# A scan loop's running sums come by transfers in place of matmuls, and two of eight samples' state updates go from VectorE to GpSimd

## The chip, the cores and the metric

One NeuronCore of a Trainium2 chip runs the whole program, which is all float32. The metric is the device time of one execution in microseconds. Three executions of the kernel before took 1654.61 to 1655.48 us, with a median of 1655.18 us.

## The reference

One inference step of a two-layer trunk, for one prompt of 256 tokens and 8 samples of one token each, with width 1024. Layer 0 mixes tokens with a Mamba-2 mixer, layer 1 with windowed attention; each is followed by a mixture of experts. The change lies in the scan of layer 0. It has 32 heads of 64 channels, a state of 128 per channel, 4 groups of heads, and chunks of 128 tokens:

```python
cs = jnp.cumsum(dt * a.reshape(G, E), axis=2)
seg = cs[:, :, :, None] - cs[:, :, None, :]
decay = jnp.exp(jnp.where(causal, seg, -jnp.inf))
cb = jnp.einsum('bcign,bcjgn->bcijg', cm, bm)
y_diag = jnp.einsum('bcijg,bcijge,bcjgep->bcigep', cb, decay, xdt)
...
y_off = jnp.einsum('bcign,bcige,bcgepn->bcigep', cm, jnp.exp(cs), h_in)
```

For the samples the recurrence is a single step: the state h (8 samples x 32 heads x 64 x 128) becomes exp(dt a) h + dt x B, and y is the sum of h C over the 128 states.

## The kernel before

The engines run in parallel, each through its own list of instructions, and meet at semaphores. No scheduler takes part: the order is written out by hand for each engine.

The scan loop has 16 turns (`XT_TILES`). A turn t handles 128 channels, which are two heads, for both chunks of the prompt and for all samples. The first 12 of 24 tiles of the input projection (`conv_tile`) are made ahead of the loop, and the other 12 inside it, one per turn; so turns 0 to 11 of TensorE are longer than turns 12 to 15.

In turn t TensorE does `conv_tile(12 + t)` while there is one, then `cs_rows(t + 1)`, `x_rows(t + 1)` (transposes), `z_tile(t + 1)` (the gate's projection) and `scan_products(t)`. `cs_rows` makes the running sums cs of the next two heads in all 128 partitions of bank 2 with four matmuls, whose left operand is one column of `dA_tok` repeated 128 times. In `scan_products` two more matmuls of the same kind make the sums of the second chunk, 64 partitions per head, and then come the products with the scores.

ScalarE turns the sums into decays (`decays`: four Relu with a bias, one Exp over 512 columns), takes the Exp of the second chunk's sums for the states (in `decay_and_state`, tile `Et`), copies projections out of PSUM (`z_copy`, `raw_copy`), and makes dt x B for the eight samples (`outer_products`, tile `outer`, eight instructions of 128x128).

VectorE in turn t does, in this order: `finish(t - 1)` (four instructions that add up y and the state of the prompt), `scores(t)` (512 columns), `decode(t - 1)` (the samples: eight instructions h = exp(dt a) h + outer, one for each sample; then one multiplication by C over 1024 columns and one sum over the states), `x_steps(t + 1)`, `convolve(12 + t)` (four instructions of 288 columns), `gate(t - 1)`, and in every other turn `sample_steps`.

GpSimd (POOL in the profile) copies a few columns, issues the transfers of states and results on its own DMA queue, spreads B and C of a group of heads over the partitions by a transfer from DRAM that reads the same rows 128 times (`spread`), and adds up the squares of the gated output (`squares`, one instruction of 128x264 in a turn). SyncE issues the weight loads and the loads of the samples' states.

Two names that recur: `link(...)` waits for the instruction before it on the same engine; `h_n`, `s_csb`, `s_cbv` and `q_st` are semaphores.

Of the kernel before, what the change touches and what calls it, by code (L numbers as in the profile page):

```python
# [5 lines left out]
ALU = mybir.AluOpType  # L6
# [34 lines left out]
ZBUF = 4  # L41

# [41 lines left out]
def bass_hybrid_step(nc, a, outs):  # L84
# [6 lines left out]
    with ExitStack() as ctx:  # L91
# [83 lines left out]
        sqsum = m(T)  # L175
        seg = m(2, 512)
# [151 lines left out]
        s_csb = sem("cs_broadcast")  # L328
# [13 lines left out]
        s_cbv = sem("decode_rows_stored")  # L342
# [74 lines left out]
        h_n = sem("last_probs_divided")  # L417
        q_st = sem("sample_queries_stored")

        bc_rows = nc.dram_tensor("sample_b_c", [2, SG, NS, N], F32).ap()  # L420
# [212 lines left out]
        def _(pool):  # L633
# [53 lines left out]

            def old_columns(i):
# [16 lines left out]
            for i in range(PRE):  # L705
                old_columns(i + 1)
                new_columns(i)
                if i == 7:
                    new_rows(0)
                elif i == 10:  # L710
                    new_rows(1)
            pool.wait_ge(s_cbp, 2)
# [3 lines left out]
            pool.wait_ge(s_cbv, 32)  # L716
# [9 lines left out]

            for t in range(XT_TILES + 1):
# [3 lines left out]
                if t == 13:  # L731
                    pool.wait_ge(s_rst, CT)
                    router_weights(0)
                if t >= 1:
                    if u % TPG == TPG - 1 and g + 1 < SG:
# [7 lines left out]
                if t >= 1:  # L743
                    pool.wait_ge(s_h, u + 1)
                    pool.dma_start(ssm_s[0, :, 2 * u:2 * u + 2].rearrange("b h p n -> (h p) b n"),
# [76 lines left out]
            for g in range(NGRP):  # L822
# [9 lines left out]
                if g == NGRP - 1:  # L832
                    pool.wait_ge(q_st, 16 * NGRP)
# [4 lines left out]
                else:  # L838
                    pool.wait_ge(q_st, 16 * (g + 1))
# [21 lines left out]
        def _(pe):  # L861
# [337 lines left out]
            def sums_over_tokens():  # L1199
                pe.wait_ge(s_tkv, 2)  # L1200
                for c in range(2):
# [3 lines left out]
                                   start=True, stop=True)  # L1205
                mm.then_inc(s_tk, 1)
# [44 lines left out]
            def z_tile(t):  # L1251
# [3 lines left out]
                if t:  # L1255
                    pe.wait_ge(s_zc, t)
# [1455 lines left out]
```

## Time and profile before

| | us |
|---|---|
| median of three executions | 1655.18 |
| the profiled execution, its own time | 1654.21 |
| its span in the profile | 1652.2 |
| turns of the scan on VectorE (first `finish` to last `gate`) | 89.2 to 250.5 |
| VectorE busy between 101.2 and 251.6 | 143.7 of 150.4 |
| TensorE busy there | 141.8 of 150.4 |
| GpSimd busy there | 46.6 of 150.4 |

The share of a busy engine over the whole span says little here: the expert layers fill most of it. What the change is worth is to be read in the stretch from 77 to 252 us, from what waits for what.

### The profile page before, as it was taken

Reading aid. Unit: us, or ns where it says so; the run is one execution under the profiler, and the core shown is the slowest. Engines: PE = TensorE matmul, PEld = TensorE weight load, DVE = VectorE, ACT = ScalarE, POOL = GpSimd, SP = SyncE. Lnnn points to the kernel's source line nnn. Section 1 sums busy time; section 2 is a strip of 40 time slices with the busy share of each in tenths; the row PEclk is TensorE's granted clock in tenths of the full one; section 3 lists DMA queues with packets and bytes.
Section 4 is the critical chain, followed back from the end, with each engine's and each line's share of the span. In section 5 each row is a group of like instructions: output and inputs, shape, how many; then the busy total and the mean of one; then the engine's idle time right before and its main releaser. Section 6 shows DMA issues by size and latency. Waiting matters only on the chain.

```text
span 1652.2 us, 21552 instructions
## 1 busy us (share of the span) xinstructions
PE 1618.3 (98%) x8117; PEld 952.5 (58%) x8117; DVE 621.6 (38%) x1355; ACT 440.7 (27%) x1153; POOL 132.1 (8%) x278
## 2 busy tenths in 40 slices
PE   9999989999999999999999999999999999999997
PEld 7888877653444344344877888877653444344342
DVE  4689993321322222124023554553421322222123
ACT  3477772211111111112143142232311111111112
POOL 1212231100000000001001202220000000000000
PEclk9999999999999999999999999999999999999999
DMA  9657677499999999999434947687599999999995
GB/s 342 201 173 220 217 214 291 153 403 403 427 428 424 428 428 425 428 425 399 166 140 154 335 176 240 184 266 293 199 401 404 428 428 424 429 428 425 428 426 223
DMA packets 106277, 538.02 MB, mean 326 GB/s; under 512 B 8508, under 2 KB 33284, under 8 KB 77234
## 3 DMA queue, kind: packets, MB, share of 16 engines
q1 hardware_dynamic: 90518, 485.20, 72.9%
q0 software_dynamic: 15360, 51.30, 9.7%
q8 instruction: 57, 0.93, 0.2%
q10 hardware_dynamic: 316, 0.37, 0.1%
q14 instruction: 26, 0.21, 0.0%
HBM read 520.61 MB, written 16.42 MB: 325 GB/s over the span
## 4 chain that ended last, share of the span: by engine, by line
PE 79%; DVE 12%; DMA 4%; ACT 3%; issue 2%; SPq 0%; DVEq 0%; ACTq 0%
PE bank L1028 25%; PE bank L1408 14%; PE bank L1040 13%; PE bank L1011 5%; PE bank L1034 4%; PE bank L863 4%; PE bank L1309 3%; DMA ring<-in_moe_w_gate_up 3%; DVE arena L2444 2%; PE bank L1337 2%; PE bank L1637 2%; DVE arena L2291 2%; PE bank L1054 1%; DVE arena L2452 1%; DVE arena L2453 1%
## 5 line engine op out<-in xcount | busy, mean ns | idle before, releaser
L1028 PE MATMUL bank<-ring,arena 128*64 128x512 f32 x1520 | 335.7, 592 | 1.7 <-DMA ring<-in_moe_w_gate_up 1.7
L1408 PE MATMUL bank<-hT,ring 128*128 128x264 f32 x1152 | 269.4, 389 | 0.2
L1408 PEld LDWEIGHTS bank<-hT,ring 128*128 128x128 f32 x1152 | 214.4, 190 | 41.2 <-issue 3.9
L1028 PEld LDWEIGHTS bank<-ring,arena 128*64 128x64 f32 x1520 | 111.7, 137 | 213.2 <-issue 212.9
L2291 DVE TENSOR_TENSOR arena<-arena,bank 128x512 f32<-128x512 f32 x32 | 34.3, 1072 | 387.9 <-ACT arena L1759 387.9
L1040 PE MATMUL bank<-ring,arena 128*64 128x512 f32 x768 | 170.1, 595 | 1.6 <-DVE arena L2212 1.6
L1034 PE MATMUL bank<-arena 128*128 128x512 f32 x256 | 126.9, 618 | 1.6 <-ACT arena L1769 1.6
L1759 ACT ACTIVATE arena<-bank 128x512 f32<-128x512 f32 x32 | 19.1, 597 | 386.9 <-PE bank L1028 386.9
L2238 DVE SCALAR_TENSOR_TENSOR arena<-arena 128x1024 f32<-128x1024 f32 x32 | 41.1, 1285 | 213.2 <-ACT arena L1769 213.2
L1028 PE MATMUL bank<-arena 128*64 128x512 f32 x512 | 112.6, 592 | 0.0
L1040 PEld LDWEIGHTS bank<-ring,arena 128*64 128x64 f32 x768 | 53.8, 137 | 101.8 <-issue 99.7
L2233 DVE TENSOR_TENSOR X<-X,bank 128x512 f32<-128x512 f32 x128 | 85.0, 683 | 24.8 <-PE bank L1034 24.7
L863 PEld LDWEIGHTS bank<-ident,arena 128*128 128x128 f32 (+5 forms) x529 | 63.0, 145 | 53.3 <-DVE arena L2291 26.3
L1309 PE MATMUL bank<-hT,ring 128*128 128x264 f32 x384 | 90.7, 393 | 0.6 <-DMA ring<-in_ssm_in_proj 0.6
L1011 PE MATMUL bank<-arena 128*128 128x224 f32 x448 | 87.1, 353 | 0.0
L863 PE MATMUL bank<-ident,arena 128*128 128x128 f32 (+5 forms) x529 | 82.9, 272 | 3.5 <-ACT arena L1984 1.0
L1011 PEld LDWEIGHTS bank<-arena 128*128 128x128 f32 x448 | 83.7, 190 | 0.0
L1034 PEld LDWEIGHTS bank<-arena 128*128 128x128 f32 x256 | 43.2, 188 | 65.4 <-issue 49.4
L1309 PEld LDWEIGHTS bank<-hT,ring 128*128 128x128 f32 x384 | 72.8, 193 | 13.1 <-DMA ring<-in_ssm_in_proj 0.7
L1028 PEld LDWEIGHTS bank<-arena 128*64 128x64 f32 x512 | 37.7, 137 | 72.2 <-issue 72.2
L1767 ACT ACTIVATE arena<-bank 128x512 f32<-128x512 f32 x32 | 19.1, 597 | 204.4 <-PE bank L1040 204.4
L1936 ACT ACTIVATE arena<-bank 128x264 f32<-128x264 f32 x72 | 27.6, 384 | 156.9 <-PE bank L1408 156.9
(348 smaller groups left out, 1739.7 us busy)
## 6 DMA issues: line engine op xcount, KB each, us to landing
ring<-in_moe_w_gate_up SPq DMA_DIRECT2D x78, 2048.0 KB, 18.1
ring<-in_moe_w_down SPq DMA_DIRECT2D x48, 2048.0 KB, 23.0
arena<-in_moe_w_gate_up SPq DMA_DIRECT2D x32, 2048.0 KB, 18.2
ring<-in_attn_qkv SPq DMA_DIRECT2D x18, 2048.0 KB, 11.6
ring<-in_moe_w_gate_up SPq DMA_DIRECT2D x34, 1024.0 KB, 17.1
arena<-in_moe_w_down SPq DMA_DIRECT2D x32, 1024.0 KB, 21.0
ring<-in_ssm_in_proj SPq DMA_DIRECT2D x10, 2048.0 KB, 14.1
out<-arena POOLq DMA_DIRECT2D x24, 512.0 KB, 4.6
```

Of the source, the lines that this page charges most:

```text
L863: return pe.transpose(out, in_, ident[0:in_.shape[0], 0:in_.shape[0]])
L1011: mm = pe.matmul(bank[4 + i % 2][:, c * 4 * FREE:(c + 1) * 4 * FREE], xn_e[:, t, d * P:(d + 1) * P], Pm[:, t, :, :].rearrange("p e s -> p ...
L1028: mm = pe.matmul(bank[j][e * SLOTS:(e + 1) * SLOTS, :], Xg[:, 4 * half + k, 2 * (p % 2) + e, :], gate_rows(2 * half + e, p, k, first)[:, j ...
L1034: pe.matmul(bank[6 + j % 2][:, :], CmT[:, (j // 2) * P:(j // 2 + 1) * P], ysl[:, j % 2, :], start=True, stop=True).then_inc(s.sc, 1)
L1040: mm = pe.matmul(bank[2 + q][e * SLOTS:(e + 1) * SLOTS, :], actT[:, k, e * SLOTS:(e + 1) * SLOTS], weights(4 + e, p)[:, k, q * 512:(q + 1) ...
L1309: mm = pe.matmul(b[:, 0:T], wv[:, k, (i % 4) * P:(i % 4 + 1) * P], hT[:, k, :], start=(n == 0), stop=(n == DT - 1))
L1337: mm = pe.matmul(bank[OUT_BANK[0][d]][:, 0:T], wv[:, k, (d % 2) * P:(d % 2 + 1) * P], conv_out[:, k, :], start=(k == 0), stop=(k == XT_TIL ...
L1408: mm = pe.matmul(bank[i % 2][:, 0:T], wv[:, k, (i % 4) * P:(i % 4 + 1) * P], hT[:, k, :], start=(n == 0), stop=(n == DT - 1))
L1637: mm = pe.matmul(bank[d % 2][:, 0:T], wv[:, k, (d % 4) * P:(d % 4 + 1) * P], yT[:, k, :], start=(k == 0), stop=(k == DT - 1))
L2233: v.tensor_tensor(xs, xs, bank[6 + j % 2][:, :], ALU.add).then_inc(done, 1)
L2238: v.scalar_tensor_tensor(out=acc_s[:, :, :], in0=ysl[:, :, :], scalar=wcol[:, bass.ds(n, 1)], in1=acc_s[:, :, :], op0=ALU.mult, op1=ALU.ad ...
L2291: v.tensor_tensor(act_r[:, :].rearrange("s (k p) -> s k p", k=4), sg[:, :].rearrange("s (p k) -> s k p", k=4), bank[1][:, :].rearrange("s ...
```

## The change

It does two things.

The running sums. Ahead of the loop two more matmuls make all 32 heads' sums in rows (32 partitions x 256 tokens, in a free part of bank 5); VectorE copies them into `sums`, which uses the place of `sqsum`; GpSimd stores them to DRAM (`store_sums`). From there GpSimd spreads the two heads of a turn over 128 partitions, 2 KB each, into `seg` (`spread_sums`), about a turn ahead of their use. `cs_rows` and the two matmuls in `scan_products` go. ScalarE reads `seg` in SBUF, takes both halves of `Et` in two instructions of 64 partitions ahead of the Relus, and overwrites `seg`. Bank 2, which is now free, becomes the second buffer of `z_tile`. VectorE's `finish` waits for TensorE's products directly, and no longer for an Exp that came behind them.

The samples. VectorE updates samples 0 to 5 (`OWN = 6`); samples 6 and 7 are updated and multiplied by C on GpSimd, in three instructions of 128x256 (`last_samples`). VectorE's sum over the states waits for the third of them.

```diff
+            def store_sums():
+
+                pool.wait_ge(s_tkv, 3)
+                pool.dma_start(sum_rows, sums).then_inc(s_cbv, 16)
+
+            def spread_sums(t):
+
+                if t < 2:
+                    pool.wait_ge(s_cbv, 16)
+                else:
+                    pool.wait_ge(s_yp, t - 1)
+                rows = sum_rows[2 * t:2 * t + 2].rearrange("h i -> (h i)").unsqueeze(0).to_broadcast([P, 2 * TP])
+                pool.dma_start(seg[:, t % 2, :], rows).then_inc((s_csb, q_st)[t % 2], 16)
...
+            def last_samples(t):
+
+                st = st_in[:, t % STATES, :, :]
+                pool.wait_ge(s_stl[t % STATES], 16 * (t // STATES + 1))
+                pool.wait_ge(s_op, t + 1)
+                two = st[:, OWN:NS, :]
+                link(pool.tensor_tensor(two, two, dAe[:, t, OWN:NS].unsqueeze(2).to_broadcast([P, NS - OWN, N]), ALU.mult))
+                pool.tensor_tensor(two, two, outer[:, OWN:NS, :], ALU.add).then_inc(h_n, 1)
+                pool.wait_ge(h_n, 2 * t + 1)
+                pool.wait_ge(s_cbc, 16 * (t // TPG + 1))
...
+                pool.tensor_tensor(st_y[:, OWN:NS, :], two, Cb[:, OWN:NS, :], ALU.mult).then_inc(h_n, 1)
...
-            def cs_rows(t):
-
-                pe.wait_ge(s_tkv, 5)
-                if t:
-                    pe.wait_ge(s_achain, 1 + 4 * t)
-                for c in range(2):
-                    for h in range(2):
-                        mm = pe.matmul(bank[2][:, (2 * c + h) * P:(2 * c + h + 1) * P],
-                                       dA_tok[:, c, 2 * t + h:2 * t + h + 1].to_broadcast([P, P]), upper[:, :],
-                                       start=True, stop=True)
-                mm.then_inc(s_csb, 1)
...
-                if t:
-                    pe.wait_ge(s_zc, t)
+                if t >= 2:
+                    pe.wait_ge(s_zc, t - 1)
...
-                for h in range(2):
-                    pe.matmul(yb[h * HD:(h + 1) * HD, 3 * P:4 * P],
-                              dA_tok[:, 1, 2 * t + h:2 * t + h + 1].to_broadcast([P, HD]),
-                              upper[:, :], start=True, stop=True)
...
             def decays(t):
-                act.wait_ge(s_csb, t + 1)
+                act.wait_ge((s_csb, q_st)[t % 2], 16 * (t // 2 + 1))
                 if t >= 2:
-                    act.wait_ge(s_yp, t - 1)
+                    act.wait_ge(s_So, t - 1)
+                    act.wait_ge(s_y, t - 1)
+                for h in range(2):
+                    r = slice(h * HD, (h + 1) * HD)
+                    act.activation(Et[r, t % 2, :], seg[r, t % 2, (2 * h + 1) * P:(2 * h + 2) * P], ACT.Exp).then_inc(s_E, 1)
...
                 if t >= 1:
                     act.wait_ge(s_h, t)
+                    act.wait_ge(h_n, 2 * t - 1)
...
             def finish(t):
 
-                v.wait_ge(s_E, t + 1)
+                v.wait_ge(s_yp, t + 1)
+                v.wait_ge(s_E, 2 * t + 2)
...
-                for b in range(NS):
+                for b in range(OWN):
                     ins = v.scalar_tensor_tensor(out=st[:, b, :], in0=st[:, b, :], scalar=dAe[:, t, b:b + 1],
                                                  in1=outer[:, b, :], op0=ALU.mult, op1=ALU.add)
...
-                link(v.tensor_tensor(st_y[:, :, :], st, Cb[:, :, :], ALU.mult))
+                link(v.tensor_tensor(st_y[:, 0:OWN, :], st[:, 0:OWN, :], Cb[:, 0:OWN, :], ALU.mult))
+                v.wait_ge(h_n, 2 * t + 2)
                 v.tensor_reduce(ysum[:, 0:NS], st_y[:, :, :], AX, ALU.add).then_inc(s_ys, 1)
```

On VectorE, one turn of the loop before, from `finish` (the first four rows) through `scores` and the samples to the first row of `x_steps`; the names in brackets are the semaphores that a row waits for:

```order
L2430 TENSOR_TENSOR arena<-bank,arena 128x128 [waits offset_decay]
L2431 SCALAR_TENSOR_TENSOR arena<-arena,bank 128x256
L2433 TENSOR_TENSOR arena<-arena 128x128 [waits vector_step]
L2436 SCALAR_TENSOR_TENSOR arena<-bank,arena 128x128 [waits state_copied]
L2423 TENSOR_TENSOR arena<-arena 128x512 [waits cb_masked,decays_then_first_halves_landed]
L2444 SCALAR_TENSOR_TENSOR arena<-arena 128x128 [waits decode_outer,decode_state_then_first_halves_landed0]
L2444 SCALAR_TENSOR_TENSOR arena<-arena 128x128 x7
L2452 TENSOR_TENSOR arena<-arena 128x1024 [waits decode_c_landed,decode_state_new]
L2453 TENSOR_REDUCE arena<-arena 128x8 [waits vector_step]
```

The same place in the changed kernel:

```order
L2459 TENSOR_TENSOR arena<-bank,arena 128x128 [waits offset_decay,scan_products]
L2460 SCALAR_TENSOR_TENSOR arena<-arena,bank 128x256
L2462 TENSOR_TENSOR arena<-arena 128x128 [waits vector_step]
L2465 SCALAR_TENSOR_TENSOR arena<-bank,arena 128x128 [waits state_copied]
L2451 TENSOR_TENSOR arena<-arena 128x512 [waits cb_masked,decays_then_first_halves_landed]
L2473 SCALAR_TENSOR_TENSOR arena<-arena 128x128 [waits decode_outer,decode_state_then_first_halves_landed0]
L2473 SCALAR_TENSOR_TENSOR arena<-arena 128x128 x5
L2481 TENSOR_TENSOR arena<-arena 128x768 [waits decode_c_landed,decode_state_new]
L2483 TENSOR_REDUCE arena<-arena 128x8 [waits pool_samples_done_then_last_probs_divided,vector_step]
```

Two of eight sample instructions have gone, the multiplication has 768 columns in place of 1024, and the sum behind it has a new wait.

On GpSimd, one turn before: `squares` stands between the issues of the two state stores:

```order
L695 COPY arena<-arena 128x8x3 [waits convolved]
L739 DMA out<-arena 128x128 [waits state_ready]
L725 TENSOR_TENSOR arena<-arena 128x264 [waits gated_squares_summed,gated_squares]
L745 DMA out<-arena 128x8x128 [waits decode_state_new]
L701 COPY arena<-arena 128x3 [waits raw_ready]
```

The same turn now:

```order
L712 COPY arena<-arena 128x8x3 [waits convolved]
L703 DMA arena<-scan_sums 128x512 [waits scan_products]
L753 TENSOR_TENSOR arena<-arena 128x256 [waits decode_outer,decode_state_then_first_halves_landed0]
L754 TENSOR_TENSOR arena<-arena 128x256 [waits pool_step]
L762 TENSOR_TENSOR arena<-arena 128x256 [waits decode_rows_summed,decode_c_landed,pool_samples_done_then_last_probs_divided]
L779 DMA out<-arena 128x128 [waits state_ready]
L745 TENSOR_TENSOR arena<-arena 128x264 [waits gated_squares_summed,gated_squares]
L786 DMA out<-arena 128x8x128 [waits pool_samples_done_then_last_probs_divided,decode_state_new]
L718 COPY arena<-arena 128x3 [waits raw_ready]
```

A transfer's issue and three two-input instructions have come in ahead of the first store; the first of the three waits for ScalarE's outer products (`decode_outer`).

## Rows read from the trace of the kernel before

**Rows 1.** The page, part 1: busy time and share of an engine.

```profile
PE 1618.3 (98%) x8117; PEld 952.5 (58%) x8117; DVE 621.6 (38%) x1355; ACT 440.7 (27%) x1153; POOL 132.1 (8%) x278
```

**Rows 2.** The chain that ended last, 76 to 104 us: start, duration, what.

```profile
91.48 0.89 PE bank L1227 x8
...
97.15 1.41 ACT arena L1807 x5
...
103.06 0.04 DVE arena L2423
```

**Rows 3.** Windows of single turns: length, busy time of each engine, granted clock.

```profile
core 0: us, PE busy (x) PEld busy (x) DVE busy (x) ACT busy (x) POOL busy (x), PEclk, DMA share, GB/s
...
112.39:122.76 10.37, 10.17 (x62) 8.30 (x60) 10.06 (x26) 9.46 (x26) 3.40 (x7) 1.00 1.09 366
...
207.58:216.40 8.82, 6.29 (x42) 4.87 (x40) 8.61 (x20) 5.04 (x19) 3.36 (x5) 1.00 0.46 132
216.40:225.42 9.02, 8.31 (x44) 6.62 (x44) 8.81 (x22) 8.93 (x23) 5.98 (x8) 0.81 0.97 196
```

**Rows 4.** Timeline of VectorE, one turn: start, duration, line, operation, sizes.

```profile
112.39 0.28 DVE L2430 TENSOR_TENSOR arena<-bank,arena 128x128 f32<-128x128 f32 x1
...
114.16 2.18 DVE L2444 SCALAR_TENSOR_TENSOR arena<-arena 128x128 f32<-128x128 f32 x8
116.38 1.65 DVE L2452 TENSOR_TENSOR arena<-arena 128x1024 f32<-128x1024 f32 x1
118.07 1.22 DVE L2453 TENSOR_REDUCE arena<-arena 128x8 f32<-128x1024 f32 x1
...
120.05 0.42 DVE L2416 TENSOR_TENSOR arena<-arena 128x256 f32<-128x256 f32 x1
120.39 0.36 DVE L2369 TENSOR_SCALAR arena<-arena,cwcol 128x288 f32<-128x288 f32 x1
120.79 1.63 DVE L2372 SCALAR_TENSOR_TENSOR arena<-arena,cwcol 128x288 f32<-128x288 f32 x3
...
122.76 0.28 DVE L2430 TENSOR_TENSOR arena<-bank,arena 128x128 f32<-128x128 f32 x1
```

**Rows 5.** Groups of VectorE and of GpSimd, 101.2 to 250.5 us: busy, mean ns.

```profile
L2444 DVE SCALAR_TENSOR_TENSOR arena<-arena 128x128 f32<-128x128 f32 x120 | 40.8, 409 | 0.0
L2452 DVE TENSOR_TENSOR arena<-arena 128x1024 f32<-128x1024 f32 x15 | 19.8, 1321 | 0.5
...
L2423 DVE TENSOR_TENSOR arena<-arena 128x512 f32<-128x512 f32 x14 | 9.5, 681 | 0.6 <-ACT arena L1798 0.6
...
L725 POOL TENSOR_TENSOR arena<-arena 128x264 f32<-128x264 f32 x15 | 11.5, 766 | 5.6 <-ACT arena L1812 5.5
```

**Rows 6.** Line 2444 alone, with its shortest, median and longest instruction in ns.

```profile
L2444 DVE SCALAR_TENSOR_TENSOR arena<-arena x128: 335/342/1362, 91.7 to 246.9; 128x128 f32<-128x128 f32 x128
```

**Rows 7.** Timeline, 124 to 128 us: VectorE beside GpSimd's `squares`.

```profile
124.54 1.25 DVE L2444 SCALAR_TENSOR_TENSOR arena<-arena 128x128 f32<-128x128 f32 x1
...
124.87 0.76 POOL L725 TENSOR_TENSOR arena<-arena 128x264 f32<-128x264 f32 x1
...
127.66 1.22 DVE L2452 TENSOR_TENSOR arena<-arena 128x1024 f32<-128x1024 f32 x1
```

**Rows 8.** Timeline of ScalarE, one turn's outer products, and GpSimd's `squares` there.

```profile
116.06 0.89 POOL L725 TENSOR_TENSOR arena<-arena 128x264 f32<-128x264 f32 x1 [1.57 <-ACT arena L1812]
...
117.65 2.43 ACT L1807 ACTIVATE arena<-arena 128x128 f32<-128x128 f32 x8
```

**Rows 9.** DMA issues: KB each, median us from issue to landing.

```profile
arena<-sample_b_c POOLq DMA_DIRECT2D x8, 512.0 KB, 4.9
```

**Rows 10.** The chain that ended last, 236 to 253 us.

```profile
241.29 1.28 ACT L1837
...
250.09 0.45 DVE arena L2461
```

**Rows 11.** Timeline of VectorE, `finish(15)`: in brackets the idle time before it and its releaser.

```profile
242.89 0.29 DVE L2430 TENSOR_TENSOR arena<-bank,arena 128x128 f32<-128x128 f32 x1 [0.93 <-ACT arena L1837]
```

More of the change, by code:

```diff
@@ L41 @@
 ZBUF = 4
+OWN = 6
 AH = 16
@@ L175, in bass_hybrid_step @@
         sqsum = m(T)
+        sums = sqsum[0:SH, 0:TP]
         seg = m(2, 512)
@@ L327, in bass_hybrid_step @@
         s_cbm = sem("cb_masked")
-        s_csb = sem("cs_broadcast")
+        s_csb = sem("scan_sums_landed")
         s_bl = sem("decode_b_landed")
@@ L416, in bass_hybrid_step @@
         y_cp = sem("own_channels_copied")
-        h_n = sem("last_probs_divided")
-        q_st = sem("sample_queries_stored")
+        h_n = sem("pool_samples_done_then_last_probs_divided")
+        q_st = sem("scan_sums_landed_then_sample_queries_stored")
+        sum_rows = nc.dram_tensor("scan_sums", [SH, TP], F32).ap()
         bc_rows = nc.dram_tensor("sample_b_c", [2, SG, NS, N], F32).ap()
@@ L710, in _ @@
                 elif i == 10:
+                    store_sums()
                     new_rows(1)
+            spread_sums(0)
+            spread_sums(1)
             pool.wait_ge(s_cbp, 2)
@@ L725, in squares @@
                 pool.tensor_tensor(sqsum[:, :], sqsum[:, :], zT[:, t % ZBUF, :], ALU.add).then_inc(s_sq, 1)
+            def last_samples(t):
[7 more added lines that the diff above has]
+                pool.wait_ge(s_cbc, 16 * (t // TPG + 1))
+                if t:
+                    pool.wait_ge(s_ys, t)
+                else:
+                    for i in range(2):
+                        pool.wait_ge(s_nst[i], 32)
+                pool.tensor_tensor(st_y[:, OWN:NS, :], two, Cb[:, OWN:NS, :], ALU.mult).then_inc(h_n, 1)
             for t in range(XT_TILES + 1):
@@ L733, in _ @@
                     router_weights(0)
+                if 1 <= t < XT_TILES - 1:
+                    spread_sums(t + 1)
                 if t >= 1:
+                    last_samples(u)
                     if u % TPG == TPG - 1 and g + 1 < SG:
@@ L838, in _ @@
                 else:
-                    pool.wait_ge(q_st, 16 * (g + 1))
+                    pool.wait_ge(q_st, 16 * (DT + g + 1))
                     if g == 1:
@@ L1205, in sums_over_tokens @@
                                    start=True, stop=True)
+                    mm = pe.matmul(bank[5][0:SH, 2 * P + c * P:3 * P + c * P], dA_tok[:, c, :], upper[:, :],
+                                   start=True, stop=True)
                 mm.then_inc(s_tk, 1)
@@ L1279, in scan_products @@
                                   xdt[:, t % 2, c, h * HD:(h + 1) * HD],
-                                  seg[:, t % 2, (2 * c + h) * P:(2 * c + h + 1) * P], start=True, stop=True)
+                                  seg[:, t % 2, (2 * h + c) * P:(2 * h + c + 1) * P], start=True, stop=True)
                 pe.matmul(yb[:, 2 * P:3 * P], xw[:, t % 2, 0, :], cbm[:, g % 2, 2, :],
@@ L1343, in _ @@
             cb_products(0)
-            cs_rows(0)
             pe.wait_ge(s_raw, 2 * PRE)
@@ L1353, in _ @@
                 if t + 1 < XT_TILES:
-                    cs_rows(t + 1)
                     x_rows(t + 1)
@@ L1473, in turn_both @@
                 else:
-                    pe.wait_ge(h_n, t + 1)
+                    pe.wait_ge(h_n, 2 * XT_TILES + t + 1)
                 if n == DT:
@@ L1830, in gain, with state_copy @@
                 act.activation(conv_out[:, t, :], conv_out[:, t, :], ACT.Copy, scale=gssm[:, t:t + 1]).then_inc(s_gn, 1)
-            def decay_and_state(t):
-                act.wait_ge(s_yp, t + 1)
-                if t >= 2:
-                    act.wait_ge(s_So, t - 1)
-                    act.wait_ge(s_y, t - 1)
-                act.activation(Et[:, t % 2, :], bank[4 + t % 2][:, 3 * P:4 * P], ACT.Exp).then_inc(s_E, 1)
+            def state_copy(t):
                 act.wait_ge(s_Sp, t + 1)
@@ L1883, in _ @@
                 if t >= 1:
-                    decay_and_state(t - 1)
+                    state_copy(t - 1)
                 if t == XT_TILES:
```

24 lines of the change are left out of this document (14 added, 10 removed).

## The prediction

> **What bounds the kernel now.** The page's first part gives TensorE 98% and VectorE 38% [rows 1], but that is an average in which the expert layers weigh most, so I went to the chain of waits around the scan. Up to 97 us it lies on TensorE: `cs_rows`, projections, `cs_rows` [rows 2]. At 97.15 it passes to ScalarE's outer products and decays, and at 103.06 to VectorE's `scores` [rows 2]. From there it stays on VectorE until the last gate at 250.09 [rows 10]. The windows of single turns say the same: in 112.39 to 122.76 VectorE is busy 10.06 of 10.37 us [rows 3]. What is left of it is gaps of some hundredths between instructions; nobody makes it wait. TensorE has about as much to do (10.17 us in that turn), but is released by VectorE's scores. In turns without a `conv_tile` it has 6.29 us of work in 8.82 [rows 3]. So a turn lasts what VectorE's list lasts: the change is worth what it does to that list, times the turns.
>
> **What it takes from VectorE.** Eight sample instructions take 2.18 us from first start to last end [rows 4]; one alone is 0.342 [rows 6], so they follow each other every (2.18 - 0.34) / 7 = 0.263 us, and two fewer save 0.53. The multiplication by C takes 1.22 us for 1024 columns [rows 7], and the one of `scores` 0.68 for 512 [rows 5]: 1.06 ns a column, so 256 fewer save 0.27. Together 0.80 us a turn. It counts from `decode(1)`, the first one in the stretch where VectorE is the bound, to `decode(15)`: 15 x 0.80 = 12.0 us.
>
> **What it takes from TensorE.** `cs_rows` is 0.89 us [rows 2], and 16 of them go, with 32 smaller matmuls. Once VectorE sets the turns this is worth nothing; TensorE then waits a little longer for the scores. It counts only ahead of 97 us, where three `cs_rows` stand in the chain: at most 2.7 us. ScalarE's own sequence behind it keeps its length (outer products, table load, decays, and one more small Exp), and GpSimd's first update comes in there, so I take 1.7 us, with bounds 0 and 2.7.
>
> At the other end, `finish(15)` waited for a table load of 1.28 us and an Exp, from 241.29 on [rows 10]. It no longer waits for that Exp, because `Et` is made a turn earlier: 0.9 us, the idle time that VectorE had there [rows 11].
>
> **The transfers.** A spread of 256 KB replaces each `cs_rows`. The nearest row is the spread of B or C, 512 KB: 4.9 us from issue to landing [rows 9]. Its issue waits for products that are made about one turn (10.4 us [rows 3]) ahead of the decays that need it, and GpSimd comes to it within 2 us. So it is hidden behind VectorE's turn with some 3 us to spare; without that cover it would cost what it is late, once a turn. The new store and wait ahead of the loop are hidden behind the projections that TensorE still has to make before `scan_products(0)`.
>
> **What it adds for VectorE.** GpSimd's three new instructions are not free neighbours. Before, one instruction of that kind (`squares`, 128x264) runs in each turn, and each time VectorE pays. At 124.54 a sample instruction takes 1.25 us in place of 0.34 while `squares` runs for 0.76 beside it [rows 6, 7]: 0.91 lost. At 116.38 the multiplication by C takes 1.65 in place of 1.22, with `squares` running from 116.06 for 0.89 [rows 4, 7, 8]: 0.43 lost. Over 15 turns, the 120 sample instructions have a mean of 409 ns against an undisturbed 342, which is 8.0 us, and the 15 multiplications 1321 against 1224, which is 1.5 us; 1.22 is that of the undisturbed one [rows 5 to 7]. That is 9.5 us for 15 `squares`: 0.63 us lost per GpSimd instruction of 0.77.
>
> Where will the three fall? The first waits for the outer products. In the turn shown these end at 117.65 + 2.43 = 120.08 [rows 8], which is when VectorE is in `x_steps` (120.05), with `convolve` (120.39 and three from 120.79) and the gate behind it, up to 122.76 [rows 4]. Nearly all of that reads two operands from SBUF, as the sample instructions do. With the C product in a row behind them the three need about 2.3 us, and that stretch is 2.7 us long. So I take the mean of the rows for each: 3 x 0.63 = 1.9 us a turn. Bounds are 0 (an instruction beside it that doesn't mind) and 0.91 each, 2.7 a turn. GpSimd's updates of turns 2 to 15 fall in the bound stretch: 14 x 1.9 = 26.5 us, with bounds 0 and 38.
>
> [...]
>
> **The new waits** should cost nothing. The sum over the states (L2453) waits for GpSimd's third instruction, which ends near the next turn's start, over 5 us before the sum (118.07 against a start at 112.39 [rows 4]); behind it on VectorE stand `x_steps`, `convolve` and the gate, so whatever it were late would lengthen the turn by as much. ScalarE's outer products wait for GpSimd's addition of the turn before, long done. On GpSimd the three are queued ahead of the store of states, whose landing frees a buffer that is loaded two turns ahead; and, once in four turns, ahead of the spread of B, which comes about 3 us later and loses most of its lead over the outer products. ScalarE is busy 9.46 of 10.37 us in its fuller turns, and 5.04 of 8.82 in an emptier one [rows 3]; a turn that grows leaves it more room.
>
> **The sum.** 1654.2 (the profiled execution) - 12.0 - 1.7 - 0.9 + 26.5 = 1666.1 us. The profiled execution is 1.0 below the median of the runs, so on their scale 1667. Behind the scan nothing takes the difference back: the products that follow start when the last gate is done, and the expert layers' first weights are loaded by then.
>
> **The rivals.**
> First, the holds are shorter than the mean. Walking the turn with holds of 0.75 us that touch two-operand instructions only: the first finds `x_steps`' first half, which reads PSUM, and delays the second half by 0.34; the second runs partly beside `convolve`'s first instruction, which has one operand of that kind (0.36 long), and delays the next by 0.35; the third delays in full, say 0.7. That is 1.4 a turn, 14 x 1.4 = 19.6, and gives 1660. [...] Against it stands the row with 0.91.
>
> Second, on the other side: GpSimd gives way. If its instructions wait for gaps in VectorE's list, instead of VectorE for them, the cost per instruction is small and the 0.80 saved stays. The price decides at (12.0 + 1.7 + 0.9) / 42 = 0.35 us per instruction: below that the kernel is faster. With 0.15 each it is 1655.2 - 14.6 + 6.3 = 1647. For it speaks that GpSimd has time, being busy only 3.4 us of a turn [rows 3]; against it, that a `squares` cost VectorE 0.63 on average.
>
> Third, TensorE becomes the bound. It loses work and waits longer, and after the turn in which it was busy 6.29 of 8.82 us its granted clock was 0.81 in the next, where it was at the lower level (1.2 GHz) for part of the turn [rows 3]. Now turns 0 to 11 leave it about 9.1 of some 11.5 us (10.17 less 0.89 and the small pair), and 12 to 15 about 5.2 of 10 (6.29 less the same). With the clock low for a part of each, a turn could cost TensorE 2 us more, just what it has to spare; if it costs 1 us beyond that in 10 turns, with the holds at their mean, the time is 1677. The same time comes out when each hold costs the full 0.91: 1655.2 - 14.6 + 38 = 1679.
>
> **The chances.** The forecast (about 1663 to 1672) 0.45; shorter holds (1658.5 to 1662) 0.17; the third rival, with full holds (over 1672), 0.14; GpSimd gives way 0.14 (1642 to 1652); and 0.10 for a price per instruction near the 0.35 at which nothing changes. A measurement here tells differences from 0.2% on, 3.3 us. So slower 0.74, same 0.11, faster 0.15. The range from 1651 to 1680 leaves out most of the rival on the other side and little above.
>
> **What would show it.** In the changed trace `cs_rows` is gone and no decays wait for a landing; six sample instructions and 768 columns on VectorE; three GpSimd instructions of about 0.75 us per turn, right behind the outer products; beside them `x_steps`' second half, `convolve` and the gate longer than before, by 1.9 us together; a turn of VectorE of about 11.5 us with no wait in it. I am wrong if those stay at their lengths, if VectorE waits for TensorE, ScalarE or a transfer, or if the sum over the states waits for GpSimd.

## The result and the profile after

The changed kernel took 1658.34 us (median of 12 runs, 1653.66 to 1659.76), the kernel before 1654.02 in the same series (12 runs, 1651.47 to 1656.68). The ratio is 1.0023, 95% interval 1.0015 to 1.003: slower by 0.23%, some 4 us. I had said 1667, 12 us slower. The direction was right, the size nearly three times too large.

The page of the changed kernel and its windows of single turns, from one `finish` to the next, with the columns of [rows 1, 3]; turn t runs from `finish(t - 1)` to `finish(t)`:

```profile
PE 1601.9 (97%) x7929; PEld 933.7 (56%) x7929; DVE 623.5 (38%) x1324; ACT 449.3 (27%) x1168; POOL 177.5 (11%) x343
```

```profile
112.12:122.86 10.74, 9.37 (x51) 7.49 (x50) 10.43 (x23) 9.74 (x29) 6.15 (x11) 1.00 0.89 291
211.40:219.43 8.03, 6.03 (x24) 4.94 (x25) 7.82 (x18) 4.68 (x16) 3.06 (x5) 0.57 0.55 178
219.43:230.30 10.87, 7.64 (x42) 5.78 (x40) 8.16 (x19) 9.38 (x23) 10.66 (x14) 0.95 0.81 162
230.30:239.74 9.44, 6.33 (x25) 5.14 (x25) 8.18 (x19) 7.56 (x24) 5.46 (x9) 0.52 0.62 177
```

The first is as announced: VectorE busy 10.43 of 10.74 us, nothing to wait for, but the turn is 10.74 and not 11.5. The next two answer to the last two of [rows 3]: turn 12 became shorter (8.03 for 8.82), turn 13 longer (10.87 for 9.02), and there VectorE is busy only 8.16 us while GpSimd is busy 10.66. That is no hold but a wait.

VectorE's groups, 101 to 255 us (busy, mean ns, idle before and its releaser):

```profile
L2473 DVE SCALAR_TENSOR_TENSOR arena<-arena 128x128 f32<-128x128 f32 x90 | 34.4, 446 | 0.0
L2399 DVE SCALAR_TENSOR_TENSOR arena<-arena,cwcol 128x288 f32<-128x288 f32 x30 | 20.4, 681 | 1.1
L2483 DVE TENSOR_REDUCE arena<-arena 128x8 f32<-128x1024 f32 x15 | 18.3, 1220 | 2.7 <-POOL arena L762 2.2
...
L2396 DVE TENSOR_SCALAR arena<-arena,cwcol 128x288 f32<-128x288 f32 x10 | 8.0, 802 | 0.0
...
L2444 DVE TENSOR_TENSOR arena<-arena 128x256 f32<-128x256 f32 x13 | 7.3, 559 | 0.4
...
L2442 DVE TENSOR_TENSOR arena<-bank,arena 128x256 f32<-128x256 f32 x13 | 5.5, 424 | 0.4
```

`convolve`'s three with two inputs have a mean of 681 ns (519 in the kernel before), its first 802 (0.36 in [rows 4]), the second half of `x_steps` 559 (0.42). Per turn that is 3 x 0.162 + 0.44 + 0.135 = 1.06 us. The reading out of PSUM (L2442, 424) and the sum (1220) are never held. The sum waited once for GpSimd, 2.2 us. How the three run side by side shows in a timeline of one turn:

```profile
108.01 0.42 DVE L2442 TENSOR_TENSOR arena<-bank,arena 128x256 f32<-128x256 f32 x1
...
108.15 0.61 POOL L753 TENSOR_TENSOR arena<-arena 128x256 f32<-128x256 f32 x1 [0.50 <-ACT arena L1839]
108.47 0.57 DVE L2444 TENSOR_TENSOR arena<-arena 128x256 f32<-128x256 f32 x1
...
108.84 0.79 POOL L754 TENSOR_TENSOR arena<-arena 128x256 f32<-128x256 f32 x1
108.96 0.83 DVE L2396 TENSOR_SCALAR arena<-arena,cwcol 128x288 f32<-128x288 f32 x1
109.71 0.73 POOL L762 TENSOR_TENSOR arena<-arena 128x256 f32<-128x256 f32 x1
109.83 2.03 DVE L2399 SCALAR_TENSOR_TENSOR arena<-arena,cwcol 128x288 f32<-128x288 f32 x3
```

The two engines take turns. VectorE's three instructions end 0.15, 0.47 and 0.4 us later than their undisturbed 0.42, 0.36 and 1.63 would; 1.0 in all. The chain that ended last shows the rest:

```profile
219.15 0.91 POOL arena L647
220.06 1.34 POOL arena L650 x2
...
224.13 1.00 POOL arena L753
225.22 0.73 POOL arena L754
...
232.61 0.70 DVE arena L2451
...
233.44 1.12 PE bank L1305 x8
...
236.14 7.49 PE bank L1364 x26
...
245.08 13.80 PE bank L1364 x62
258.88 0.45 PE bank L1397 x2
```

GpSimd issues the router's weight loads (L647, L650) from 219.15 to 223.5 and only then comes to its samples; the outer products and decays of the next turn are late by it, so `scores(14)` too (232.61). From there the chain does not go back to VectorE, as it did before [rows 10]: it stays on TensorE, which has `scan_products(14)`, 26 matmuls, `scan_products(15)` and 62 matmuls to do, up to the sum of squares (L1397). That takes 24.6 us before (227.50 to 252.13, with 1.2 us of waiting for `scores(15)` in it) and 25.3 now (233.44 to 258.72, without a wait but partly at the lower clock). At full clock and with no wait it is 22.4, as e7 shows below. So `scores(14)` and `scores(15)` set the end of the scan, each with TensorE's work behind it, and what VectorE saves behind them is lost. Where the 6.6 us went that separate the two profiled executions at this point:

| stretch | before | after | difference |
|---|---|---|---|
| start to `finish(1)` | 101.20 | 101.10 | -0.1 |
| ten turns with `conv_tile` | 106.38 | 110.30 | +3.9 |
| turn 12 | 8.82 | 8.03 | -0.8 |
| turn 13, router's loads | 9.02 | 10.87 | +1.9 |
| `finish(13)` to the products of 14 | 2.08 | 3.14 | +1.1 |
| TensorE from there to L1397 | 24.63 | 25.28 | +0.6 |

### The profile page after: what moved, and what is told of

It reads as the page before. It is cut to its first block, busy times and chain, and to the rows that moved or that the text cites. A ratio compares the mean times of both kernels' runs of the same rounds, so it can differ in the third digit from the quotient of the medians.

```text
span 1654.3 us, 21280 instructions
## 1 busy us (share of the span) xinstructions
PE 1601.9 (97%) x7929; PEld 933.7 (56%) x7929; DVE 623.5 (38%) x1324; ACT 449.3 (27%) x1168; POOL 177.5 (11%) x343
## 4 chain that ended last, share of the span: by engine, by line
PE 79%; DVE 11%; DMA 5%; ACT 3%; issue 2%; POOL 1%; SPq 0%; DVEq 0%; ACTq 0%; POOLq 0%
PE bank L1069 25%; PE bank L1433 14%; PE bank L1081 13%; PE bank L1052 5%; PE bank L1075 4%; PE bank L904 4%; PE bank L1364 4%; DMA ring<-in_moe_w_gate_up 3%; PE bank L1336 3%; PE bank L1662 2%; DVE arena L2473 2%; DVE arena L2318 2%; DVE arena L2399 1%; PE bank L1095 1%; DVE arena L2483 1%
```

## What varies behind the scan

The spans differ by only 2.1 us (1652.2 and 1654.3). The chain of before, then of after, at the first gather of expert rows of each layer (32 matmuls on TensorE):

```profile
309.27 5.45 PE bank L1054 x32
...
1178.90 6.04 PE bank L1054 x32
```

```profile
315.85 3.83 PE bank L1095 x32
...
1183.21 3.83 PE bank L1095 x32
```

The windows over these give a granted clock of 0.69 and 0.59 before, 1.00 after: 3.8 us of the difference come from here. The same choice recurs in every kernel (3.8, or 5.4 to 6.9). A third place is a load of an expert's weights near 1560 us, for which TensorE waited 0.6 to 1.0 us in most executions and 2.7 in some, with the lower clock behind the longer wait. Two profiles of the same text (e12 and e17 below), line L1068 in each:

```profile
1557.62 7.09 PE L1068 MATMUL bank<-ring,arena 128*64 128x512 f32 x32 [0.72 <-DMA ring<-in_moe_w_gate_up]
```

```profile
1560.06 8.78 PE L1068 MATMUL bank<-ring,arena 128*64 128x512 f32 x32 [2.71 <-DMA ring<-in_moe_w_gate_up]
```

These two agree within 0.1 us at 1195 us, with both gathers at 3.83, and are 4.1 apart at the end (spans 1648.2 and 1652.3). So below I give the whole time with its interval, and beside it the stretch from `finish(1)` to L1397 of the profiled execution: 150.9 us before, 157.6 after.

## Experiments

Each kernel had 4 to 12 runs, against 23 to 35 of the kernel before. Samples 6 and 7 are left out in e4, e5 and e13.

**The two halves alone.** e1: sums by transfers, all samples on VectorE. e2: samples on GpSimd, sums by TensorE.

```diff
-OWN = 6
+OWN = 8
...
-                    last_samples(u)
```

> The running sums come by transfers, as in the changed kernel, but VectorE updates all eight samples and GpSimd none. Theory A (the loss comes from the samples' part: VectorE held by GpSimd's two-input instructions, 1.2 us a turn against 0.80 saved, and GpSimd's queue late in the last turns): the turns with a projection go back to about 10.6 us, nothing waits for GpSimd, and the time is 1651 to 1655, the kernel before or up to 3 us less. Rival B (the loss comes from the sums: the store and the spreads come late, or TensorE with less to do falls to the lower clock): 1656 to 1660, with turns near 11 us.

> Running sums on TensorE as in the kernel before; samples 6 and 7 on GpSimd as in the changed one. Theory A: the whole loss and more is here: turns of about 11.0 us, a wait for GpSimd behind the router's weight issues, 1657 to 1662. Rival B: at or under the kernel before, 1650 to 1655.

e1: 1652.71 us, ratio 0.9995 (0.9984 to 1.0007), stretch 151.4. e2: 1656.29, ratio 1.0021 (1.0009 to 1.0033), stretch 155.2. By the times the samples carry the whole loss, and the sums are worth nothing either way. By the stretches the samples alone carry 4.3 of the 6.7 us and the sums 0.5; the other two come with both together. They lie behind `finish(13)`: without `cs_rows` TensorE has a granted clock of 0.52 in turn 14 (0.81 in e2), and from the products of 14 to L1397 it takes 25.3 us (23.7 in e2).

**What a GpSimd instruction costs.** e4 leaves the three out, e5 puts two writes without input in place of each, e13 one copy with one input. The first of the three in e5:

```diff
+                def two_writes():
+                    link(pool.memset(st_y[:, OWN:NS, :], 0.0))
+                    return pool.memset(st_y[:, OWN:NS, :], 0.0)
...
-                link(pool.tensor_tensor(two, two, dAe[:, t, OWN:NS].unsqueeze(2).to_broadcast([P, NS - OWN, N]), ALU.mult))
...
+                link(two_writes())
```

In e13 it is `link(one_read(outer))`:

```diff
+                def one_read(src):
+                    return pool.tensor_copy(st_y[:, OWN:NS, :], src[:, OWN:NS, :])
```

> The changed kernel with GpSimd's three instructions left out: samples 6 and 7 are not updated and count as zero, VectorE still does six. This is the saving without the holds. Theory A: turns with a projection fall from 11.03 to about 9.8 us (10.64 less 0.80), no VectorE instruction beside them is longer than alone, the time is 1640 to 1647. Rival (the turns are set by TensorE or ScalarE once VectorE is shorter): turns stay above 10.4 and the time is 1650 or more.

> The changed kernel with each of GpSimd's three two-input instructions replaced by two memsets of 128x256 on the same tile, which write SBUF and read nothing (samples 6 and 7 are not updated and count as zero); all waits stay. Theory A1 (VectorE is held through what GpSimd reads): the instructions beside the memsets keep their lengths (128x256 in 0.42, 128x288 in 0.36 and 0.52 us), and turns with a projection fall from 11.03 to the 10.0 us that they take with no such work. Theory A2 (any work of GpSimd on SBUF holds VectorE): they stay longer and the turns are over 10.6. The time: 1646 to 1650 by A1, 1654 or more by A2.

> The changed kernel with each of GpSimd's three instructions on two inputs replaced by a copy of 128x256 with one input, at the same place in its list. Samples 6 and 7 are left out of the computation. Without any of the three it was 1647.0, with pairs of writes without input in their place 1649.5, with the three themselves 1658.3. If it is reading that excludes VectorE's instructions on two inputs, a copy of some 0.3 to 0.5 us holds them for about half as long as an instruction of 0.75: sample instructions of VectorE some 450 ns against 424 to 440 with writes, convolve's at 600 or more against 519, time 1653. If only instructions with two inputs exclude each other, the instructions of VectorE stay at 519 and 424 and the time is 1649.5.

e4: 1647.04, ratio 0.9953 (0.9937 to 0.9969), stretch 146.0. e5: 1649.46, ratio 0.9974 (0.996 to 0.9988), 149.1. e13: 1646.99, ratio 0.996 (0.9947 to 0.9973), 147.0. VectorE's groups in e5, then in e13, of the lines that are L2399, L2396 and L2444 in the changed kernel:

```profile
L2401 DVE SCALAR_TENSOR_TENSOR arena<-arena,cwcol 128x288 f32<-128x288 f32 x30 | 15.6, 519 | 1.1
...
L2446 DVE TENSOR_TENSOR arena<-arena 128x256 f32<-128x256 f32 x13 | 5.5, 424 | 0.4
...
L2398 DVE TENSOR_SCALAR arena<-arena,cwcol 128x288 f32<-128x288 f32 x10 | 4.1, 411 | 0.0
```

```profile
L2400 DVE SCALAR_TENSOR_TENSOR arena<-arena,cwcol 128x288 f32<-128x288 f32 x30 | 16.1, 535 | 1.1
...
L2445 DVE TENSOR_TENSOR arena<-arena 128x256 f32<-128x256 f32 x13 | 6.0, 465 | 0.4
...
L2397 DVE TENSOR_SCALAR arena<-arena,cwcol 128x288 f32<-128x288 f32 x10 | 4.8, 480 | 0.0
```

Writes don't hold the instructions with two inputs (519 and 424), but `convolve`'s first is longer beside them (411, in four of ten turns 450 to 506). Copies with one input of 0.40 us hold a little (535, 465 and 480). With the instructions on two inputs it is 681, 559 and 802. Of the two answers that I had written down for e13, the second is the nearer. But a copy is also shorter than what it replaces, and e12 below, whose instructions have two inputs and 128 columns and are as short, has 561, 433 and 536. So e13 alone does not tell inputs from length; e16 does.

e5's stretch is 3.1 us longer than e4's although nearly nothing is held: at 136.95 VectorE waited 1.8 us for a load of a state, and at 219.38 the sum waited 2.1 us for GpSimd.

The ten turns take 100.2 us in e4 and 110.3 in the changed kernel: 1.01 a turn for three. The lengths above gave 1.06, so **0.35 us each**. The saving reads 106.4 less 100.2 in ten turns, 0.62 a turn where I had 0.80. But in e4 `scores` wait 3.4 us for ScalarE's decays in these turns (0.6 before, none in the changed kernel), and VectorE's busy time falls from 102.7 us before to 93.7. On VectorE's own list the 0.80 is therefore there; with it, what the changed kernel adds is (3.9 + 8.0) / 10 = 1.19 a turn, 0.40 per instruction (an estimate from these turns and [rows 4, 5, 7]). What goes beyond 1.06 lies on `finish` and on samples beside `squares`.

**How the price grows.** e6 gives four samples to GpSimd. e12 gives one, with the router's loads behind the loop (as in e3 below); e17 is e12 again, e14 has them in the loop.

```diff
-OWN = 6
+OWN = 4
```

In e12, e14 and e17 it is 7.

> The changed kernel with four samples instead of two on GpSimd, so that its three instructions have 512 columns, about 1.5 us each, and VectorE saves another 0.80 us a turn. Theory A (a hold grows with the length of GpSimd's instruction): holds go from about 1.0 to 2.4 us a turn, which eats the second 0.80 and more: turns of 11.5 to 12, 1662 to 1672; GpSimd's three take 4.5 us behind the outer products and may be waited for. Rival (a hold is a fixed cost per instruction, about 0.33 us): turns near 10.3, 1650 to 1654.

> The kernel with the router weights' loads issued behind the loop, and one sample on GpSimd in place of two: three instructions of 128x128 a turn. VectorE saves half, 0.26 and 0.14, 0.40 us a turn. If a hold costs what the other instruction lasts (six instructions of 512 columns, 1.04 to 1.32 us, cost most; three of 256 cost 0.32 each), 128 columns of about 0.4 us cost 0.15 to 0.2 each, 0.5 a turn: conv turns of about 10.65, 1655. If a hold costs the same whatever the length, 0.32 each: turns of 10.9, 1657.4 or more. If the three fit into gaps: turns of 10.2, 1650.

> The kernel with one sample on GpSimd and the loads behind the loop, the same text as before, because its 1649.0 came from six runs alone and from a profile in which both gathers of experts took 3.8 us, where other kernels have 5.4 in one of them. If it is faster than the kernel before by itself: 1649 again, ratio about 0.997. If it was luck with the clock in the gathers: 1651 to 1652, ratio 0.998 to 0.9995.

> The changed kernel with one sample on GpSimd in place of two, and nothing else: the router weights' loads stay inside the loop. With them behind the loop it was 1649.0 with one sample. If the move of the loads was worth little here as well, because the end hangs on TensorE (it was 0.9 us with two samples): 1650. If GpSimd's list is short enough with 128 columns that nothing waits for it: 1649.0. If the loads make the sum over the states wait in turn 12, as with two samples (2.2 us), and that reaches the end: 1651.5.

e6: 1674.88, ratio 1.0126 (1.0108 to 1.0143). e12: 1648.96, ratio 0.997 (0.9959 to 0.9982). e17: 1651.97, ratio 0.9989 (0.9978 to 1.0). e14: 1654.09, ratio 1.0007 (0.9998 to 1.0015). The mean turns with a `conv_tile` are 10.57 (e12) and 10.59 (e17), as against 10.92 with two samples and the loads behind the loop, and 12.2 with four. The stretches of e12 and e17 are 151.4 and 150.8, that of the kernel before is 150.9. So one sample on GpSimd is worth nothing in the scan. That e12's 0.3% comes from what varies behind it is the likely reading: e17 is the same text, and its interval reaches 1. e14, with the loads in the loop, has the same turns (10.57) and a stretch of 152.2, 1.4 more than e17.

With 0.40 us saved for each sample and 10.64 us a turn before, the lengths of the turns leave 0.33 us of holds for one sample, 1.08 for two and 3.16 for four (an estimate, with e12, e3 and e6). The holds grow faster than the work that is moved, while the saving grows only with it.

**Inputs or number.** The product with the decay is written with the decay as a scalar of each partition, one tensor input in place of two: e15 with one sample, e16 with two (two instructions of 128 columns there), both with the loads behind the loop.

```diff
-                link(pool.tensor_tensor(two, two, dAe[:, t, OWN:NS].unsqueeze(2).to_broadcast([P, NS - OWN, N]), ALU.mult))
+                for b in range(OWN, NS):
+                    ins = pool.tensor_scalar(st[:, b, :], st[:, b, :], dAe[:, t, b:b + 1], None, ALU.mult)
+                link(ins)
```

> One sample on GpSimd, loads behind the loop, and the first of its three instructions (the product with the decay) written with the decay as a scalar of each partition: one tensor input in place of two. Copies with one input left VectorE's instructions at their undisturbed length (1647.0 with all three replaced). If only instructions with two inputs exclude VectorE's, one hold in three goes: turns 10.45 in place of 10.57, 1647.5. If the operand of the scalar counts as a second input, or the instruction takes longer than the 0.44 it had: 1649.0 or more.

> Two samples on GpSimd, loads behind the loop, and the first of the three instructions (0.63 us, 256 columns) replaced by two of 128 columns with one tensor input and the decay as scalar. If only two inputs exclude: one hold in three goes, 0.32 us a turn, conv turns 10.6 in place of 10.9, and 1653.5 in place of 1657.4. If the price goes by the number of GpSimd's instructions and not by their inputs: four in place of three, 11.2, 1661.

e15: 1652.40, ratio 0.9995 (0.9983 to 1.0007), turns of 10.51; it is not told apart from e17. e16: 1653.60, ratio 0.9995 (0.9986 to 1.0004), a stretch of 150.9 and turns of 10.59 against e3's 10.92: the third of a microsecond that was expected, with four instructions in place of three. One of its turns:

```profile
163.48 1.26 POOL L754 TENSOR_SCALAR arena<-arena 128x128 f32<-128x128 f32 x2 [0.52 <-ACT arena L1840]
...
163.77 0.42 DVE L2445 TENSOR_TENSOR arena<-arena 128x256 f32<-128x256 f32 x1
164.11 0.48 DVE L2397 TENSOR_SCALAR arena<-arena,cwcol 128x288 f32<-128x288 f32 x1
...
164.63 2.33 DVE L2400 SCALAR_TENSOR_TENSOR arena<-arena,cwcol 128x288 f32<-128x288 f32 x3
...
164.82 0.92 POOL L756 TENSOR_TENSOR arena<-arena 128x256 f32<-128x256 f32 x1
```

Beside the two with one tensor input VectorE's instructions with two keep their lengths: `x_steps`' second half has 424 to 436 ns in all ten turns, `convolve`'s three at most 551 until the addition (164.82 here) comes. `convolve`'s first is held a little: 471 to 482 ns in six of ten turns, 361 to 370 in the others. So the price goes by the instructions with two inputs, not by the number, and not by length alone (each of the two takes 0.59 us or more). The size of the gain is partly luck. In three of the ten turns the two came so late that the addition fell beside the gate and `finish`, where it held nothing twice and 0.53 us once, and these three turns make 2.2 of the 3.3 us. In this form the change to two samples is level with the kernel before.

**GpSimd's order.** e3 issues the router's loads behind the loop; e9 does so too and moves the first of the three beside VectorE's sum.

```diff
-                if t == 13:
-                    pool.wait_ge(s_rst, CT)
-                    router_weights(0)
...
+            pool.wait_ge(s_rst, CT)
+            router_weights(0)
             squares(XT_TILES - 1)
```

> The changed kernel, with the five issues of the router's weights (4.4 us of GpSimd's queue) moved from turn 13 to behind the loop. Theory A: VectorE no longer waits for GpSimd in turn 13 (2.2 us) nor for the decays that follow from it (1.4 us); the last gate comes about 3 us earlier and TensorE's last products with it, by 3 to 6 us if the low clock there goes too: 1652 to 1656. If the wait was only where slack would have been anyway: 1657 to 1659.

> The kernel with the router's weights issued behind the loop, and with GpSimd's first instruction (state times decay), which doesn't need the outer product, moved to where VectorE sums over the states: an instruction with one input, 1.22 us, that was 1.22 beside every GpSimd instruction so far. Theory A: one of three holds goes, 0.3 to 0.4 us a turn, so 1652.5 to 1654.5. Rival (where GpSimd's instruction lies makes no difference, or it lands beside the multiplication by C): 1656.5 to 1658.5.

e3: 1657.38, ratio 1.002 (1.0011 to 1.0029), stretch 153.8. e9: 1657.49, ratio 1.0023 (1.0014 to 1.0033), stretch 154.6. In e3 turn 13 has 9.24 us in place of 10.87 and the sum's 2.2 us wait is gone. By its stretch the scan is 3.8 us shorter, but its profiled execution has both gathers at the lower clock and the 2.7 us wait, and the medians, each within some 1 us, show no more than 1. So the queue order is shown in the scan and not in the time. e9 failed: the moved instruction runs beside the sum without holding it (1220 ns), but the two that are left cost as much as the three did. `x_steps`' second half has 712 ns against 531 in e3 and `convolve`'s first 766 against 735, its three 604 against 695; the mean turn is 10.96 against 10.92.

**The clock.** In turns 12 and 14 it is 0.57 and 0.52, the engine having waited 4.6 and 3.1 us for scores. e7 and e10 are e3 with idle matmuls ahead of the products (e7: 14, and 26 in the last turns; e10: 6, then 12, 4, 12), e11 is e1 with those of e10.

```diff
+                if 8 <= t < XT_TILES - 1:
+                    busy(4 + t % 2, 14 if t < 12 else 26)
```

> The kernel with the router's weights issued behind the loop, and with 14 idle matmuls of 128x128 in TensorE's waits of turns 8 to 11 and 26 in those of turns 12 to 14, into columns of banks 4 and 5 that nobody reads. Theory C (TensorE, left with less work, falls to 1.2 GHz in these turns and is then the bound at the loop's end): the granted clock is 1.00 to the end of the loop, the products behind scan_products(14) take 5.95 in place of up to 7.5 us, and the time falls by 2 to 3 us against the same kernel without them, to 1654 or 1655. Rival: the clock has no part, the time stays within 1 us of 1657, or rises where the idle matmuls delay the products.

> The kernel with the router weights' loads issued behind the loop, and with a few idle matmuls ahead of the scan products, where TensorE waits: 6 a turn in turns 8 to 11, then 12, 4 and 12 in turns 12, 13 and 14. In the run with 14 and 26 each took 0.23 us and the granted clock stayed at 1.00, but 26 of them (6 us) made VectorE wait. Twelve are 2.8 us, and without them TensorE waits 4.6, 1.3 and 3.4 us in those three turns. Theory (the end hangs on TensorE, whose clock falls where it waits): scan products of turn 14 in 2.0 us less what they lost (1.12 and 0.80 and 1.06 go to 0.66, 0.49 and 0.61, which is 1.2 us) and the 26 matmuls behind them in 5.95 in place of 6.32; together 1.5 us earlier, so 1656 in place of 1657.4. Rival (the tail hangs on VectorE or ScalarE): the clock rises, nothing moves, 1657.4. Second rival: the idle matmuls cost more than they give, 1659.

> The kernel with the running sums by transfers alone, GpSimd without samples, and the same few idle matmuls (6 a turn in turns 8 to 11, then 12, 4, 12). Without them it was 1652.7, with scan products of turn 14 at the lower clock (1.12, 0.80, 1.06). Theory: 1.5 us earlier, 1651.2, a ratio to the kernel before of 0.999. Rival: unchanged, 1652.7; or TensorE, which waits only 3.7, 1.0 and 4.2 us there, is made late and the time is 1654.

e7: 1662.74, ratio 1.0049 (1.0033 to 1.0066): too many, 6 us of them delayed the products. e10: 1656.67, ratio 1.0015 (1.0006 to 1.0024), stretch 154.2. e11: 1653.18, ratio 0.9998 (0.9988 to 1.0007), stretch 151.1. TensorE in e10:

```profile
232.14 0.66 PE L1306 MATMUL bank<-arena 128*64 128x128 f32 x8 [0.18 <-DVE arena L2452]
...
233.50 5.95 PE L1365 MATMUL bank<-arena,ring 128*128 128x264 f32 x26
240.43 0.66 PE L1306 MATMUL bank<-arena 128*64 128x128 f32 x8 [0.98 <-DVE arena L2452]
```

The matmuls are back at full clock (0.66 in place of e3's 1.12, 5.95 in place of 6.32), and the next products wait 0.98 for `scores(15)`. From the products of 14 to the sum of squares it is 24.0 us, as in e3. The rival that I had named holds: the clock rises and nothing moves, because `scores(15)` ends last there. In e7, with the scores there in time, the same stretch has 22.4 (241.90 to 264.30). In the changed kernel itself `scores(15)` was done at 241.6 and its products began at 243.56: the low clock costs up to 2.0 us in that profile, and 0.6 in e3's (238.3 and 238.89). No whole time shows it.

## Why the prediction was wrong in size

The step that failed is the price of a hold: "So I take the mean of the rows for each: 3 x 0.63 = 1.9 us a turn." Beside the three it is 1.06 a turn, 0.35 each, and 1.19 with all that VectorE's list gained. The mean came from `squares`, which falls amid sample instructions and the multiplication by C, all on two SBUF inputs [rows 5, 7]. The three new ones follow each other and fall beside `x_steps` and `convolve`: the first starts while VectorE reads PSUM, and for the second and third VectorE waits only until GpSimd has finished what it is in, and then has its turn. That is nearly the walk of the first rival (0.34, 0.35, 0.7), smaller still, and in one point other: it took `convolve`'s first as untouched, and that one has 0.44 of the 1.06. Its 1660 is the nearest number on record. I set it aside for one row of 0.91.

With 1.19 in place of 1.9 the sum gives 1654.2 - 14.6 + 14 x 1.19 = 1656.3, on the runs' scale 1657.3, only 1.0 from the median. That is in part luck, because errors in the other steps cancel:

- "So a turn lasts what VectorE's list lasts": right for the ten turns, and so is the 0.80. With the holds away it would not be: in e4 ScalarE's decays end last in some turns.
- "It counts from decode(1) ... to decode(15)": wrong. From `scores(14)` on TensorE's 22 to 25 us set the end, so neither the last savings nor the 0.9 for `finish(15)` count. In the same way only 12 turns of holds count, not 14.
- The 1.7 us ahead of 97 us did not come: `finish(1)` is at 101.10, before at 101.20. "The new store and wait ahead of the loop are hidden" is the step that was wrong there. The chain of the changed kernel ahead of the loop, in which before only TensorE stands from 76 to 97 us [rows 2]:

```profile
73.05 4.98 DMA scan_sums<-arena
...
78.31 1.16 POOL arena L703 x2
...
80.05 2.78 DMA sample_b_c<-arena
...
83.12 3.72 DMA arena<-sample_b_c
86.86 2.45 ACT arena L1839 x8
```

GpSimd waits for the landing of `store_sums`, issues two spreads, and only then the transfers of B and C, for which the first outer products wait until 86.86 (86.57 before). The same chain stands in all 16 kernels with the new sums, and not in e2. In 15 of them `finish(1)` comes 27.4 to 28.8 us after the store's issue (30.1 in e6). It varies from 98.4 to 103.7, because that issue varies from 70.8 to 75.5; why it does stays open.

- The spreads are hidden in the loop, as said: no wait for their landing behind the first turns. e1 is level.
- "The new waits should cost nothing": wrong once. I had the queue of GpSimd, but not the router's five issues of 0.9 us in it (3.0 us with the wait behind it).
- TensorE's lower clock came where the third rival saw it, in the light turns, and cost up to 2.0 us in the profile, at the end alone; in the turns it is hidden by the waits.
- "Behind the scan nothing takes the difference back": true of the mechanism, but single executions differ there by up to 4 us, by the clock of two gathers and one weight load. The 6.6 us of the profiled scan and the 4.3 of the medians differ by less than that.
- GpSimd gives way (second rival): only in part. Its instructions are held too (a copy of e13, 0.39 at its shortest, takes up to 0.65 beside VectorE). The deciding price was 0.35, and the measured one is 0.35 to 0.40. The kernel is slower all the same, because the gains at both ends, 2.6 us, are missing, savings behind `scores(14)` don't count, and the queue costs 3.

The Trainium skill ("SBUF — State Buffer", Who interferes with whom) keeps a VectorE instruction with at most one SBUF input out of the exclusion only outside the two-port modes, and names `tensor_scalar` among those that can enter them and then contend with GpSimd. The trace agrees with both: L2442, with its other input in PSUM, keeps its 424 or 425 ns in every kernel, and L2396, a `TENSOR_SCALAR` from SBUF to SBUF, goes from 0.36 to 0.80; in e5 it is longer even beside writes, where those with two inputs are not. That it runs in such a mode is not shown here. By the same section VectorE instructions with two SBUF inputs contend with a GpSimd instruction that reads SBUF. The copies of e13 and the `TENSOR_SCALAR` of e16 read SBUF, and beside them `convolve`'s three take at most 0.58 and 0.55 us for 0.52, `x_steps`' second half at most 0.65 and 0.44 for 0.42. That is far from a full exclusion, and here the measurement decides.

## What to carry to other kernels

Price a hold by walking the neighbours that the instruction will have, not by a mean taken beside others; the train of three GpSimd instructions alternated with VectorE and cost less each (0.35 to 0.40) than one alone amid two-input work (0.63). None of the kernels with samples on GpSimd is clearly faster in the scan than the kernel before. The two-sample version became level when its first instruction had one tensor input, and did not when that instruction was moved beside the sum. Find the last point at which the engine that you relieve still sets the end (here `scores(14)`), list everything that stands in the queue of the engine that you load, a wait for a landing too, and before you believe 0.2% see where two executions of the same text differ.

## What I had not expected of the hardware

- A `TENSOR_SCALAR` with one tensor input in SBUF is held on VectorE (360 ns undisturbed, mean 802, 1475 with four samples on GpSimd). Beside GpSimd's `TENSOR_SCALAR` in e16 it is held by 0.12 at most, beside e5's writes by 0.14.
- On GpSimd a copy of 128x256 takes 0.40 us at the median, a write of the same size 0.31, a two-input instruction 0.61 to 0.79; but a `TENSOR_SCALAR` of only 128 columns takes 0.61 (e15), where the two-input product of 128 columns takes 0.40 (e12).
- The gather of expert rows takes 3.8 us in some profiled executions and 5.4 to 6.9 in others, with the same work just ahead of it; in the two kernels looked at the granted clock is 1.00, or 0.69 and 0.59. What decides it stays open.
